# Spreading eight sample queries over all partitions: from four-byte products of 8 rows to rounded products of 40 rows (rounded part and residue)

**Profiler page.** How to read it: one execution, slowest core, us unless ns; L and a number is a source line. 1 busy time by engine, 2 the same in 40 slices (tenths; PEclk the granted TensorE clock), 3 DMA queues, 4 the chain that set the end, 5 groups by cost and what they waited for, 6 DMA issues and landing times.

```text
span 1601.2 us, 32321 instructions
## 1 busy us (share of the span) xinstructions
PE 1555.5 (97%) x12500; PEld 1507.2 (94%) x12500; DVE 1050.0 (66%) x1636; ACT 804.2 (50%) x1296; POOL 106.4 (7%) x137
## 2 busy tenths in 40 slices
PE   7999999999999999999999799999999999999998
PEld 5999999999998899999988579999999999999998
DVE  4578756666656567775558757666567786576654
ACT  4566545444453456564345546444355754454442
POOL 1000011000210000000220000000110000200000
PEclk9999999999998999999999899999999999999999
DMA  5444555555564348886667615555554445555553
GB/s 191 157 160 135 162 181 184 183 183 177 165 196 140 126 146 264 290 278 206 240 235 277 239 61 179 182 183 171 193 189 159 146 149 182 185 177 179 179 178 103
DMA packets 268085, 292.66 MB, mean 183 GB/s; under 512 B 6068, under 2 KB 260404, under 8 KB 267982
## 3 DMA queue, kind: packets, MB, share of 16 engines
q1 hardware_dynamic: 264860, 283.32, 53.5%
q0 software_dynamic: 2544, 7.83, 1.4%
q10 hardware_dynamic: 578, 0.08, 0.0%
HBM read 282.99 MB, written 8.22 MB: 182 GB/s over the span
## 4 chain that ended last, share of the span: by engine, by line
PE 89%; DVE 4%; ACT 3%; DMA 2%; issue 1%; SPq 0%; POOL 0%; DVEq 0%; POOLq 0%; ACTq 0%
PE banks L498 26%; PE banks L500 26%; PE banks L502 26%; ACT whi L464 2%; DVE wlo L472 1%; PE banks L965 1%; PE banks L2088 1%; PE banks L1449 1%; PE banks L956 1%; DMA raw<-in_w_in_c 1%; PE banks L519 1%; PE banks L2222 0%; DMA raw<-in_w_in_b 0%; PE banks L2259 0%; DMA raw<-in_w_in_a 0%
## 5 line engine op out<-in xcount | busy, mean ns | idle before, releaser
L464 ACT ACTIVATE whi<-raw 128x1024 fp32r<-128x1024 f32 (+1 forms) x480 | 500.7, 1044 | 628.3 <-PE banks L502 542.5
L472 DVE TENSOR_TENSOR wlo<-raw,whi 128x1024 fp32r<-128x1024 f32 (+1 forms) x480 | 580.7, 1211 | 340.6 <-ACT whi L464 340.2
L498 PE MATMUL banks<-xh,whi 128*128 128x264 f32 x2560 | 742.5, 290 | 5.2 <-DVE xl L620 4.4
L500 PE MATMUL banks<-xl,whi 128*128 128x264 f32 x2560 | 728.0, 284 | 0.0
L502 PE MATMUL banks<-xh,wlo 128*128 128x264 f32 x2560 | 727.4, 284 | 0.0
L498 PEld LDWEIGHTS banks<-xh,whi 128*128 128x128 f32 x2560 | 485.3, 190 | 9.3 <-DVE xl L620 5.3
L500 PEld LDWEIGHTS banks<-xl,whi 128*128 128x128 f32 x2560 | 485.6, 190 | 0.8 <-issue 0.5
L502 PEld LDWEIGHTS banks<-xh,wlo 128*128 128x128 f32 x2560 | 482.7, 189 | 0.0
L498 PE MATMUL banks<-acth,whi 128*128 128x264 f32 x1216 | 346.2, 285 | 1.5 <-DVE actl L1707 1.5
L500 PE MATMUL banks<-actl,whi 128*128 128x264 f32 x1216 | 345.4, 284 | 0.0
L502 PE MATMUL banks<-acth,wlo 128*128 128x264 f32 x1216 | 345.1, 284 | 0.0
(11 more groups left out here) (325 smaller groups left out, 1080.0 us busy)
## 6 DMA issues: line engine op xcount, KB each, us to landing
raw<-in_w_up SPq DMA_DIRECT2D x88, 1024.0 KB, 4.9
raw<-in_w_in_a SPq DMA_DIRECT2D x48, 1024.0 KB, 5.0
raw<-in_w_down SPq DMA_DIRECT2D x32, 1024.0 KB, 5.0
raw<-in_w_out_a SPq DMA_DIRECT2D x24, 1024.0 KB, 5.0
raw<-in_w_down SPq DMA_DIRECT2D x16, 768.0 KB, 4.3
raw<-in_w_in_b SPq DMA_DIRECT2D x12, 1024.0 KB, 5.1
raw<-in_w_in_c SPq DMA_DIRECT2D x12, 1024.0 KB, 5.2
states<-in_state_gla SPq DMA_DIRECT2D x8, 512.0 KB, 6.2
```

The costliest lines, as they stand in the source:

```text
L464: act.activation(whi[:, slot, 0:k, side], raw[:, slot, 0:k, side], ACT.Copy)\
L472: dve.tensor_tensor(wlo[:, slot, 0:k, side], raw[:, slot, 0:k, side], whi[:, slot, 0:k, side].bitcast(F32), ALU.subtract)\
L498: pe.matmul(bank[:, 0:TOK], whi[:, slot, c, side], rh[:, c0 + c, :], start=(c0 + c == 0), stop=False)
L500: pe.matmul(bank[:, 0:TOK], whi[:, slot, c, side], rl[:, c0 + c, :], start=False, stop=False)
```

**Timings so far.**

- time, median of 3 runs: 1595.71 us (1594.8 to 1595.91)
- span of the profiled execution: 1601.2 us
- TensorE busy in the span: 1555.5 us, 97%
- VectorE busy: 1050.0 us, 66%
- ScalarE busy: 804.2 us, 50%
- the spread products L2088: 32 records, 833.7 to 891.6 us

**Computes.**

```python
def moba_qkv(h, w_in):
    bsz, L, _ = h.shape
    q, k, v = jnp.split(h @ w_in, 3, axis=-1)
    return (q.reshape(bsz, L, MOBA_HEADS, MOBA_DH), k.reshape(bsz, L, MOBA_HEADS, MOBA_DH),
            v.reshape(bsz, L, MOBA_HEADS, MOBA_DH))
...
            qs, kn, vn = moba_qkv(hs, w_in_c[j])
            pad = (-(past_len + l_dec)) % MOBA_BLOCK
            os_ = moba_attention(qs, gather_paged(cache_k[j], page_table, kn, pad),
                                 gather_paged(cache_v[j], page_table, vn, pad), pos_s, rel_bias)
```

**Patch.**

`sel` and the sample queries become float32r operands with 40 partitions. `q_parts` takes the place of `vts[:, 0:1024]`: partitions 0 to 7 hold the queries' rounded part (written by ScalarE in place of the old copy), partitions 32 to 39 their residue (the difference, written by two new VectorE instructions in step 8), and the partitions between hold zeros. `sel` has its ones in row b and in row 32 + b, so one product adds rounded part and residue. Two clears by VectorE in step 2 make the zeros, and ScalarE fills `sel` in step 4 with two copies instead of one, after a wait for the clears. The semaphore `q_copied` gives way to `q_cleared`, `q_hi` and `q_lo`. The spread products keep their places and their 512 columns.

```diff
@@ -71,6 +71,7 @@
 NORM_STEPS = 4
+LO_ROW = 32
 SQ_STEPS = 2 * DC + 1
@@ -283,7 +284,8 @@
-        sel = over("sel", "tbuf", 0, [NSAMP, NSAMP, P])
+        sel = over("sel", "tbuf", 0, [LO_ROW + NSAMP, NSAMP, P], F32R)
+        q_parts = over("q_parts", "vts", 0, [LO_ROW + NSAMP, D], F32R)
@@ -361,7 +363,9 @@
-        q_copied = sem("q_copied")
+        q_cleared = sem("q_cleared")
+        q_hi = sem("q_hi")
+        q_lo = sem("q_lo")
@@ -2081,11 +2085,11 @@
                     b = SPREAD_AT[i]
-                    pe.wait_ge(q_copied, 2)
-                    pe.wait_ge(sel_made, 1)
+                    pe.wait_ge(q_lo, 2)
+                    pe.wait_ge(sel_made, 2)
                     need(pe, q_ready, b)
                     for e in range(2):
-                        mm = pe.matmul(QB[:, e, :], sel[:, b, :], vts[:, e * 512:(e + 1) * 512], start=True,
+                        mm = pe.matmul(QB[:, e, :], sel[:, b, :], q_parts[:, e * 512:(e + 1) * 512], start=True,
                                        stop=True, skip_group_check=True)
                     mm.then_inc(q_spread, 1)
@@ -2108,8 +2112,17 @@
                 split_lo(dve, 2 * (p + SLOTS) + half + 1, slot, half, KC)
+                if i == 2:
+                    dve.memset(sel[:, :, :].bitcast(F32), 0.0).then_inc(q_cleared, 1)
+                    dve.memset(q_parts[:, :].bitcast(F32), 0.0).then_inc(q_cleared, 1)
                 if i == 5:
                     vector_rows(dve)
+                if i == DC:
+                    for e in range(2):
+                        side = slice(e * 4 * P, (e + 1) * 4 * P)
+                        dve.wait_ge(q_hi, e + 1)
+                        dve.tensor_tensor(q_parts[LO_ROW:LO_ROW + NSAMP, side], QB[0:NSAMP, e, :],
+                                          q_parts[0:NSAMP, side].bitcast(F32), ALU.subtract).then_inc(q_lo, 1)
                 for n in keys_at(i):
                     key_scores(dve, n)
@@ -2156,13 +2169,16 @@
                 if i == 4:
-                    act.activation(sel[:, :, :], ident[0:NSAMP, 0:NSAMP].unsqueeze(2)
-                                   .broadcast_to([NSAMP, NSAMP, P]), ACT.Copy).then_inc(sel_made, 1)
+                    act.wait_ge(q_cleared, 2)
+                    for row in (0, LO_ROW):
+                        act.activation(sel[row:row + NSAMP, :, :], ident[row:row + NSAMP, row:row + NSAMP]
+                                       .unsqueeze(2).broadcast_to([NSAMP, NSAMP, P]), ACT.Copy)\
+                            .then_inc(sel_made, 1)
                 if i == DC:
                     for e in range(2):
                         act.wait_ge(q_turned, 4 * e + 4)
-                        act.activation(vts[:, e * 4 * P:(e + 1) * 4 * P], QB[0:NSAMP, e, :], ACT.Copy)\
-                            .then_inc(q_copied, 1)
+                        act.activation(q_parts[0:NSAMP, e * 4 * P:(e + 1) * 4 * P], QB[0:NSAMP, e, :], ACT.Copy)\
+                            .then_inc(q_hi, 1)
```

**After the run.** The edit saved 0.59% of the run time.

The changed kernel takes 1586.94 us (median of 4 runs, 1582.16 to 1589.07) against 1595.81 us (4 runs, 1594.80 to 1596.82): ratio 0.9941, interval 0.9929 to 0.9953, so 7.5 to 11.3 us less. In a second measurement beside the experiments it is 0.993 (0.9908 to 0.9953).

What follows compares the result with a forecast made beforehand. TensorE was taken to bound the kernel, VectorE close behind before attention. TensorE would lose 11.5 us, VectorE allows 10.4, additions cost zero: 1595.7 - 10.4 = 1585.3 us, range 1581.5 to 1590 (0.83), own range 1583 to 1588.

Steps and rivals of the forecast that it cites:

- a spread over 0.61 us: Sign of a wrong prediction: one sample's query spread on TensorE outlasting the 0.61 us up to which the gain stays the same.
- weight pieces landing later than 8 us after their request: Sign of a wrong prediction: weight transfers in tiles 9 to 23 arriving later than 8 us; 6.7 was assumed.
- the two limits: Earliest start of attention's first VectorE instruction: 891.15 us by TensorE's work, 892.30 by VectorE's; the later decides.
- Where the gain is made: Between tile 9 and attention: shorter spread products let attention's first VectorE instruction start 10.4 us earlier.
- the stretch: From VectorE's start of tile 9's `feat` to its first attention instruction, where the 10.4 us gain was forecast.
- The spread: TensorE's two products spreading one sample's query over the partitions, eight times from tile 9: 0.47 us each instead of 1.91.
- the prediction's own rule for s: Attention's first VectorE instruction starts at the later of 892.30 and 902.67 - 8 x (1.91 - s), s being one spread's time.
- VectorE decides, by 1.15 us: Ahead of attention, VectorE's limit comes 1.15 us after TensorE's, so the gain is 10.4 us and not 11.5.
- Weight loads: In the spread products, loads of 0.184 us overlap the products; rival, chance 0.07: serial loads, spread 0.83, 1587.1 us.
- The additions: Clears, second selector copy, rounded part and residue in tiles 2 to 8: covered by other work, up to 0.5 us for subtractions.
- The clock rival: In attention, TensorE's half clock ends one or two rounds later (0.10; one: 1589.9 us), three (0.04; 1599) or earlier (0.06; 1581.5).
- the slow landing: A weight piece's transfer before attention takes 6.7 us of the 9.45 us from request to need, leaving 1.5 us.

Runs made afterwards that it cites:

- second trace: Either kernel profiled again with no edit: tile 9's `feat` to attention's first VectorE instruction took 68.83 us before the change and 59.13 us in the changed kernel.
- late splits: VectorE's splits of steps 20 to 23 moved into attention, in either kernel: the changed kernel so edited took 1581.95 us, 0.9903 of before.

**Why the prediction was right, point by point.**

The time came 1.6 us over the forecast (1586.94 against 1585.3), and the mechanism was the one forecast: TensorE's time falls with the spreads until VectorE's own work is as long. Yet two of the things that the prediction had named as showing it wrong did come, a spread over 0.61 us and weight pieces landing later than 8 us after their request. They hardly moved the number, because the two limits lie so close.

- *Where the gain is made*: right. 10.4 us were forecast for the stretch; it measured 9.90 and 9.70, and 8.87 between the medians.
- *The spread*: mis-sized, 0.47 us against 0.66. The step that failed is "A four-byte instruction takes twice 0.233 by that step, which fits 0.478, so its weight load is hidden": dividing 1.91 by four put the once-per-spread 0.2 us into the product's step. The product's own step was right, 0.23 for 0.233. TensorE thus loses 8 x 1.25 = 10.0 us instead of 11.5. By the prediction's own rule for s that makes a gain of 10.0.
- *VectorE decides, by 1.15 us*: not shown, and not so with s = 0.66. With 10.0 the two limits are level, 58.83 for TensorE and 58.46 for VectorE, and the stretch is 58.93. The missing half microsecond is TensorE's, and it is the size of the spread again: tiles 10 and 11 take VectorE 4.09 and 4.04 us instead of 3.86, as their splits wait for a rounding that had to wait for TensorE's tile, and the last split adds 0.1. For the same reason the idle ahead of attention didn't grow (5.46 us, 5.45 before).
- *Weight loads*: hidden, as the rows said. Two more products cost 0.23 each though a load takes 0.185; with the loads ahead of them it would have been 0.41. The overlap rule of the Trainium skill ("TensorE: Matmul & The Clock Gate", Part 3, The mechanism) doesn't hold for these products, whose row groups are the same, unless it is read with the background weight buffer that the same section names; no run here shows that buffer.
- *The additions*: right, all covered. Clears 0.91 us each (0.9 forecast); they came just before tile 3's `feat`, and the span from tile 0's to tile 9's shows nothing of it (27.15 and 27.27 us; before, 27.45 and 26.99). Subtractions 0.67 each, ending as the first spread came due, which they delayed by 0.06 (its weight load waited 0.2).
- *The clock rival*: no loss in attention. It takes 44.74 and 44.69 us in the changed kernel, 45.97 and 44.79 before. The half-clock stretch, from about 882 to 899 now, is as long as in the second trace of the kernel before (894 to 911). The rival's premise, a longer idle, didn't come about. The warning against idle gaps in the Trainium skill (same page, "Why this matters for your kernels") was therefore not put to the test by the change; with late splits two shorter gaps, 1.16 and 1.53 us, were followed by half clock as well.
- *Transfers*: the slow landing was mis-sized. 6.7 us were taken; the two pieces of the output projection landed after 7.4 and 7.0 us in the first trace, which left 0.2 and 0.8 until they were rounded, and after 8.5 and 8.1 in the second, which stopped VectorE for 0.21. Over the stretch the core's transfers move 303 and 304 GB/s, 260 before; what made the same requests land later in the second trace isn't shown.

**What to carry to other kernels.**

A saving on the busiest engine is worth what the next engine allows, stretch by stretch: add up each engine's steps there, from rows without waits, before pricing the edit. When instructions of one kind stand in short runs between others, take a step from the middle of a run and the once-per-run part by itself. And compare stretches between marks rather than spans: two executions of one kernel differed by 9 us here, as much as the change.

**What the runs showed of the hardware.**

- Inside a spread a 512-column float32r product steps on in 0.23 us; the four-byte form is two instructions of 0.43 each. Both pay about 0.2 us once for each spread, and what makes it isn't shown. The number of rows made no difference: 0.66 us with 8 or 40 rows in float32r, 1.91 and 1.92 in four bytes.
- The granted clock isn't a function of the program alone. After the same wait of TensorE for VectorE, which ended at 487.7 and at 485.0, one execution of the kernel before ran at 0.50 through 490 to 495, and another at 1.00. In attention it stood at half after an idle of 5.46 us in the changed kernel, and after idles of 1.16 and 1.53 us, with 1.4 us of work between, with late splits. What decides it stays open.
